# One modulation unit taken from before the sample attention, and one added among the gate-up chunks

**Trace summary.** How to read it: one execution, slowest core, us unless ns; L and a number is a source line. 1 busy time by engine, 2 the same in 40 slices (tenths; PEclk the granted TensorE clock), 3 DMA queues, 4 the chain that set the end, 5 groups by cost and what they waited for, 6 DMA issues and landing times.

```text
span 1455.9 us, 29242 instructions
## 1 busy us (share of the span) xinstructions
PE 1313.6 (90%) x11923; PEld 1171.8 (80%) x11923; DVE 892.4 (61%) x1208; ACT 631.1 (43%) x690; POOL 217.9 (15%) x170
## 2 busy tenths in 40 slices
PE   4899799757877989999997999997999999999996
PEld 2788545336765678999997999995999999999995
DVE  2565733363435355554465667484788888988886
ACT  1454223321331133333223052333677778778773
POOL 0000134100000100000653013160101120120220
PEclk9999989788987989999998999997899999999997
DMA  8566699535223234445333434344699999999995
GB/s 330 214 225 226 237 368 390 200 117 231 111 99 156 109 144 179 157 158 188 120 127 145 170 130 140 131 181 166 241 340 377 358 357 356 383 368 351 364 375 237
DMA packets 52783, 336.91 MB, mean 231 GB/s; under 512 B 6464, under 2 KB 6608, under 8 KB 23440
## 3 DMA queue, kind: packets, MB, share of 16 engines
q1 hardware_dynamic: 42048, 295.21, 53.6%
q0 software_dynamic: 10640, 40.32, 8.2%
HBM read 323.77 MB, written 11.73 MB: 230 GB/s over the span
## 4 chain that ended last, share of the span: by engine, by line
PE 73%; issue 9%; DVE 8%; DMA 4%; ACT 3%; DVEq 1%; POOL 1%; POOLq 0%; SPq 0%; ACTq 0%
PE ps L345 35%; PE ps L2571 5%; PE ps L2573 5%; PE ps L2572 5%; PE ps L357 2%; PE ps L507 2%; DMA ring<-in_w_mod 1%; PE ps L1083 1%; PE ps L2538 1%; PE ps L1658 1%; PE ps L1666 1%; PE ps L1122 1%; PE ps L1758 1%; ACT wexp L334 1%; ACT wsplit L334 1%
## 5 line engine op out<-in xcount | busy, mean ns | idle before, releaser
L2498 DVE TENSOR_TENSOR wexp<-ring,wexp 128x2816 fp32r<-128x2816 f32 x98 | 300.7, 3088 | 47.6 <-ACT wexp L334 47.5
L334 ACT ACTIVATE wexp<-ring 128x2816 fp32r<-128x2816 f32 x98 | 249.5, 2553 | 23.3 <-DMA ring<-in_exp_w 14.3
L345 PE MATMUL ps<-hx_hi,wsplit 128*128 128x320 f32 x1088 | 250.8, 314 | 5.3 <-DVE wsplit L1916 2.7
L345 PEld LDWEIGHTS ps<-hx_hi,wsplit 128*128 128x128 f32 x1088 | 185.1, 189 | 14.2 <-issue 9.2
L334 ACT ACTIVATE wsplit<-ring 128x2048 fp32r<-128x2048 f32 (+1 forms) x60 | 119.7, 1996 | 120.0 <-PE ps L345 69.8
L2571 PE MATMUL ps<-wexp,xg_hi 128*128 128x352 f32 x512 | 169.1, 330 | 1.0 <-issue 0.2
L345 PE MATMUL ps<-hx_lo,wsplit 128*128 128x320 f32 x544 | 168.9, 310 | 0.0
L2573 PE MATMUL ps<-wexp,xg_lo 128*128 128x352 f32 x512 | 165.4, 323 | 0.0
L2572 PE MATMUL ps<-wexp,xg_hi 128*128 128x352 f32 x512 | 165.2, 323 | 0.0
L324 POOL TENSOR_TENSOR wsplit<-ring,wsplit 128x2048 fp32r<-128x2048 f32 (+1 forms) x16 | 86.4, 5399 | 339.6 <-ACT wsplit L334 339.6
L345 PE MATMUL ps<-wexp,he_hi 128*128 128x256 f32 x704 | 128.6, 285 | 0.0
(11 more groups left out here) (423 smaller groups left out, 2344.1 us busy)
## 6 DMA issues: line engine op xcount, KB each, us to landing
ring<-in_exp_w SPq DMA_DIRECT2D x102, 1408.0 KB, 8.4
ring<-in_w_mod SPq DMA_DIRECT2D x48, 1024.0 KB, 7.7
ring<-in_ffn_gu SPq DMA_DIRECT2D x22, 1024.0 KB, 4.8
arena<-in_cache_k SPq DMA_DIRECT2D x64, 256.0 KB, 5.7
arena<-in_cache_v POOLq DMA_DIRECT2D x64, 256.0 KB, 5.7
ring<-in_w_in_o SPq DMA_DIRECT2D x16, 1024.0 KB, 4.8
ring<-in_w_in_e SPq DMA_DIRECT2D x13, 1024.0 KB, 5.4
ring<-in_ffn_down SPq DMA_DIRECT2D x8, 1408.0 KB, 6.0
```

The lines of the kernel that those rows point to most:

```text
L334: return nc.scalar.activation(out, in_, ACT.Copy)
L345: mm = nc.tensor.matmul(out, u, v, start=first and p == 0, stop=last and p == 2)
L2498: eng.tensor_tensor(lo, ring[:, expert_slot(j), :], hi.bitcast(F32), ALU.subtract).then_inc(lo_exp, 1)
```

**Timings so far.**

| what | value |
|---|---|
| time, median of 3 runs | 1453.79 us (1450.86 to 1463.43) |
| profiled execution, its own time | 1457.76 us |
| profiled execution, span | 1455.9 us |
| TensorE busy | 1313.6 us (90%) |
| VectorE busy | 892.4 us (61%) |
| ScalarE busy | 631.1 us (43%) |
| GpSimd busy | 217.9 us (15%) |
| HBM read and written | 323.77 MB and 11.73 MB, 230 GB/s over the span |
| chain that ended last | PE 73%, issue 9%, DVE 8%, DMA 4%, ACT 3% |

**Task.**

```python
mod = jax.nn.silu(c) @ p['w_mod'][i] + p['b_mod'][i]
sh1, sc1, g1, sh2, sc2, g2 = jnp.split(mod[:, None, :], 6, axis=-1)
hn = _rmsnorm(x, p['norm1_g'][i]) * (1.0 + sc1) + sh1
...
x = x + g1 * mix
hn = _rmsnorm(x, p['norm2_g'][i]) * (1.0 + sc2) + sh2
...
x = x + g2 * ffn
```

**Change tried.** Unit 4 no longer stands between the first projection and the sample attention. The recurrence computes units 4 to 9 in the places of 5 to 10, and the gate-up chunks carry units 10 and 11, the second one among chunks 4 to 7 as the first is among chunks 0 to 3.

```diff
-N_MOD_A, N_MOD_B, N_MOD_GU = 2 * 4, 9 * 4, 1 * 4
+N_MOD_A, N_MOD_B, N_MOD_GU = 2 * 4, 8 * 4, 2 * 4
 N_MOD_IN = 2
-N_MOD_ATTN = 3 * 4
+N_MOD_ATTN = 2 * 4
...
-FIRST_GU, UNITS_GU = 9, 1
+FIRST_GU, UNITS_GU = 8, 2
 GU_ORDER = []
 for _i in range(UNITS_GU):
     _c = 4 * _i
...
     def rwkv_prep_tensor(pe):
         pe.wait_ge(rp["gates"], 1)
         pe.wait_ge(rwkv_in, 64)
-        pe.wait_ge(mod_ready, 4 + 1 + 1)
...
-        mod_tensor(pe, G_MOD1, 3, 5)
+        mod_tensor(pe, G_MOD1, 2, 4)
...
-        mod_tensor(pe, G_MOD1, 4, 6)
+        mod_tensor(pe, G_MOD1, 3, 5)
...
-    MOD_TILE = (5, 6, 7)
+    MOD_TILE = (4, 5, 6)
...
             if item == ("in", 8):
                 first_keys(sp)
-        phase(G_MOD1 + N_MOD_ATTN - 4, 4, a["w_mod"], N_MOD_A + N_MOD_ATTN - 4)
         other_keys(sp)
         phase(G_MOD1 + N_MOD_ATTN, 2 * 4, a["w_mod"], N_MOD_A + N_MOD_ATTN)
...
         in_e_scalar(act)
-        mod_scalar(act, G_MOD1, 2, 4)
         sattn_newvalues(act, 0, 0)
...
         sattn_queries(dve, 1, 0)
-        mod_vector(dve, 4)
         sattn_max(dve, 0, 0)
...
         in_e_tensor(pe)
-        mod_tensor(pe, G_MOD1, 2, 4)
+        pe.wait_ge(mod_ready, 4 + 1)
         sattn_scores(pe, 0, 0)
-        pe.wait_ge(mod_ready, 4 + 1 + 1)
         sattn_tensor(pe, 0, True, True)
```

More of the change, by code:

```diff
@@ L1287, in rwkv_prep_scalar @@
         nc.scalar.activation(sub_rows, sub_rows, ACT.Sqrt).then_inc(sub["root"], 1)
-        mod_scalar(act, G_MOD1, 3, 5)
+        mod_scalar(act, G_MOD1, 2, 4)
         act.wait_ge(rp["prep"], 1)
         exps_scalar(0)
-        mod_scalar(act, G_MOD1, 4, 6)
+        mod_scalar(act, G_MOD1, 3, 5)
     def rwkv_prep_tensor(pe):
@@ L1359, in rwkv_prep_vector @@
                                 ALU.mult)
-        mod_vector(dve, 5)
+        mod_vector(dve, 4)
         scaled_vector(dve, 0)
         scaled_r_vector(dve, 0)
-        mod_vector(dve, 6)
+        mod_vector(dve, 5)
         nc.vector.memset(stV[:, :, :], 0.0)
@@ L1629, in first_products @@
                 pe.wait_ge(sub["done"], 1)
-                pe.wait_ge(mod_ready, 4 + 2 + 2)
+                pe.wait_ge(mod_ready, 3 + 2 + 2)
         for k, r, c in BLOCKS:
@@ L1810, in rwkv_post_scalar @@
         nc.scalar.activation(post_rows, post_rows, ACT.Sqrt).then_inc(po["root"], 1)
-        mod_scalar(act, G_MOD1, 8, 8 + 2, 6)
+        mod_scalar(act, G_MOD1, 7, 7 + 2, 6)
     def rwkv_post_tensor(pe):
@@ L1830, in rwkv_post_tensor @@
         head_sums(post_sq, 4).then_inc(po["sum"], 1)
-        mod_turn(pe, 7 + 2)
-        mod_sums(pe, G_MOD1, 8, 8 + 2, 6)
+        mod_turn(pe, 6 + 2)
+        mod_sums(pe, G_MOD1, 7, 7 + 2, 6)
         pe.wait_ge(po["scale"], 1)
-        pe.wait_ge(modrow_ready, 8 + 2 + 1)
+        pe.wait_ge(modrow_ready, 7 + 2 + 1)
         head_cast(post_rows, 4).then_inc(po["cast"], 1)
         pe.wait_ge(mix_ready, 1)
-        mod_turn(pe, 8 + 2, 6)
+        mod_turn(pe, 7 + 2, 6)
     def rwkv_post_vector(dve):
@@ L1855, in rwkv_post_vector @@
                                 ALU.add).then_inc(po["var"], 1)
-        mod_vector(dve, 7 + 2)
+        mod_vector(dve, 6 + 2)
         dve.wait_ge(po["root"], 1)
@@ L1869, in rwkv_post_vector @@
         nc.vector.tensor_tensor(yT, yT, gg[:, :, :], ALU.mult).then_inc(mix_ready, 1)
-        mod_vector(dve, 8 + 2, 6)
+        mod_vector(dve, 7 + 2, 6)
     def rwkv_scalar(act):
```

**Outcome.** Run time went up by 0.72%.

The changed kernel took 1468.88 us (median of 20 runs, 1464.52 to 1475.91), the kernel before 1458.7 us on the same chip (median of 20, 1450.86 to 1466.46). The ratio is 1.0072, interval 1.0056 to 1.0088: 10.5 us slower (8.2 to 12.8). The profiled execution took 1470.06 us, its span is 1468.1 us.

The account below looks back on a forecast made before the run. The prediction took full DMA to bound the attention from 175 us and TensorE the gate-up chunks. It summed -3.5 + 6.7, some 3 us slower, from 1453.8 to about 1457 us; predicted 1456.5 us, range 1449 to 1462 us.

Parts of the forecast that it names:

- a gain of 3.5 us: Between first projection and sample attention: without the unit, scores start about 5.2 us earlier; 3.5 us gained, between 2.7 and 5.2.
- a cost of 6.7 us: Second unit among the gate-up chunks, on TensorE's path: four products 4.2 us, 2.4 us idle, two short transposes; about 6.7 us.
- within 1%: Whole kernel: time changes by no more than 1% either way; chance 0.95, against 0.02 faster and 0.03 slower.
- the unit's last 1 MB: Before the attention: of the unit's 4 MB only the last chunk displaces cache pages, 2.7 us at 388 GB/s.
- the thinner stretch before 175 us: DMA just before the attention, at 285 GB/s: filling it adds perhaps one more us to the gain.
- Its products: Second unit among the gate-up chunks: four products of 1.04 us on TensorE, 4.2 us.
- The wait: Gate-up chunks: the second unit repeats the first unit's wait for a late chunk load, 2.4 us idle on TensorE.
- The strongest way to the other side: Attention held by computation: all 5.2 us come through, full clock 1.8 us longer, second unit costs 4.6 us; about 1451.5 us.

**Why the prediction was wrong.**

**The main cause.** The change is slower because a modulation unit among the gate-up chunks is paid in full on the busiest engine, and the place that it left was worth nothing that the times show. With the second unit added to the kernel before and nothing removed, the time rose by 9.5 us (ratio 1.0065, 1.004 to 1.009); with the unit before the attention removed and none added, it did not move (0.9998, 0.9971 to 1.0025, or -0.3 us, between -4.2 and +3.6 us); the whole change cost 10.5 us (1.0072, 1.0056 to 1.0088).

**The direction was right, the size was not.** The forecast was some 3 us slower, 1456.5 us with a range of 1449 to 1462 us, as a gain of 3.5 us against a cost of 6.7 us; "within 1%" was the likeliest case and is what happened. The direction came out because the cost outweighs the gain whether or not there is one. The base moved as well: the three runs known beforehand had a median of 1453.79 us, twenty runs give 1458.7 us. But the difference itself was 10.5 us and not 3.2 us. Of the 7.3 us between, some 3.2 us are the gain that did not come, some 2.8 us the cost that was set too low, and 1.3 us are left over; each is uncertain by 3 us or more.

**The step that failed first: a gain of 3.5 us at the attention.** It was argued that nothing runs in that place but the unit's own loads and products, that the unit's last 1 MB displaces cache pages, 2.7 us at 388 GB/s, and that the thinner stretch before 175 us would fill up. It did not fill: from 168 to 175 us the DMA engines went from 285 to 156 GB/s. SyncE issued the second sample's keys there at the same pace with the unit and without it, one page each 1.1 to 1.2 us, and no other cache page was issued before the first values. For something else does run in that place: VectorE's last token shift, and GpSimd issues the first cached values only after it, at 173.72 us with the unit and 173.45 us without it, eight pages at 1.2 us each; the first sample can't be finished before the last of them lands. So TensorE, with its scores 5.5 us early, waited until 187.97 us for values, and then ran them at a lower granted clock (a mean of 0.67 from 185 to 195 us; 6.61 us for the 16 products that took 3.65 us before). After one sample 1.0 us of lead was left. It stayed at 1.0 us up to the sixth sample's turn, for both kernels took 10.4 us a sample; at the first recurrence product it was 0.4 us. With the unit removed alone the lead after the first sample was 1.9 us, and in the changed kernel with another load order among the gate-up chunks, whose scores started at 170.27 us, that sample ended 1.2 us later than in the kernel before. In the three executions without the unit and without other edits of the attention, the first recurrence product came at 275.3, 277.1 and 277.9 us, in the two with it at 278.3 and 278.7 us: about 1.7 us on average, against 3.5 us forecast. Even that does not show in the times: from there to the gate-up the same five executions differ by up to 6.6 us, with no order by whether the unit was there (238 and 243 us with it; 239, 240 and 244 us without). A second comparison of times, the changed kernel against the kernel before with one unit more, puts the removal at +1.0 us; together with the -0.3 us that makes +0.4 us, give or take 2.9 us (an estimate that treats the intervals as independent).

The Trainium skill, "DMA: Bandwidth & Descriptors", section "Anatomy of one DMA — SWDGE (gpsimd) path", gives a transfer issued from GpSimd a fixed 2.0 us plus its bytes at 436 GB/s. By that, an estimate for a cache page of 256 KB is 2.6 us. The trace does not agree for a loaded queue: from issue to landing the median of these pages is 5.7 us.

**The other term: a cost of 6.7 us was probably too low, by 2 to 3 us.** With the unit added alone it measured 9.5 us, between 5.8 and 13.1 us, so the time by itself does not exclude 6.7 us. Its products were sized rightly: with the load order changed so that nothing waits, the four chunks with the unit took 32.8 us against 28.2 us without one, 4.6 us. The wait was foreseen (2.4 us, worked out from times in the trace of before, where the idle time itself is 2.7 us; in the changed kernel it measured 2.7 us, and 1.9 us in the kernel before with one unit more). What was left out is what follows the wait: the chunk after it ran at a mean granted clock of 0.81, between the levels of 1.2 and 2.4 GHz, and took 8.84 us instead of 7.04 us. This does not happen in every execution: the row that the forecast took the wait from showed 7.30 us for the chunk behind it, at full clock, and so did the execution with one unit more, where the whole unit cost 6.7 us to the tenth. That agreement is luck: it is the fastest of that kernel's ten executions (1462.7 us against a median of 1467.9 us). With the clock loss the unit cost 8.9 us in the changed kernel and 9.1 us in the changed kernel with the next weights held back. Changing the second unit's load order, which removes both the wait and the slow chunk, took 4.3 us out of the stage and 4.2 us out of the time (ratio 1.0043, 1.0019 to 1.0067; its interval overlaps that of the changed kernel).

**What the profiled spans add.** The two differ by 12.2 us, and only the 8.9 us of the second unit belong clearly to the change. The +3.0 us of the first unit's chunks is one execution's slow load (8.76 us) and slow chunk (8.84 us): from the first gate-up chunk to chunk 4 the other kernels with that unit unchanged took 37.0 to 38.5 us, the kernel before 38.1 us and the changed one 41.1 us. The +1.5 us of the down projection are a slow stretch of the same kind: after an idle time of 2.2 us its first 8 us ran at a mean granted clock of 0.79 and its 528 products took 79.2 us, where in the kernel before, after the same idle time, they ran at 1.00 and took 77.7 us. The kernel before with one unit more and the changed kernel with the other load order show it too; the kernel with the removal alone and both kernels with the next weights held back do not. The last 2.4 us were not traced to a place.

**The clock may have a larger part, which is not shown.** Over the 31 executions of the kernel before that were measured beside four of the experiments, the time falls as the mean granted clock rises (correlation -0.84, about 1 us for each 0.001). That mean is 0.937 there, 0.934 with the unit removed alone as with one added alone, and 0.932 in the changed kernel. By that slope, as an estimate, some 3, 3 and 5 us of the times go with a lower clock. So the removal may have gained near 3 us that a lower clock took back, as it did in the first sample; no run separates the two.

**The strongest way to the other side** was that all 5.2 us come through because the attention is held by its computation. In the kernel before that was nearly so for the first sample: TensorE had no wait for values there. Without the unit the values came last at once, and the removal alone left the time where it was. A wait that ends last in the old trace says nothing of what stands right behind it.

**What to carry to other kernels.**

Before pricing the removal of a wait, look for the next input that the waiting engine will need and when that one is issued: here it was the cached values, whose first issue lay 4.2 us behind the scores' new start and did not depend on what was removed. Work whose loads fell into idle DMA time ahead of a stage with full DMA was nearly free where it stood; moved into a stage where TensorE hardly rests, it was paid in full. A late load there cost its wait and, in some executions, a slow stretch behind it, so when small products are put between large ones, spread them so that the last large chunk's load does not queue behind theirs.

**What was not expected of the hardware.**

GpSimd needed 1.22 us from one 256 KB page to the next, though each issue shows 0.54 us: eight pages take 9 us to issue, more than the 5.7 us that one takes to land. The same 48 products took 7.04 us in a steady run. The seven traces hold ten places where TensorE waited for a gate-up chunk behind a unit's last products: after seven of these waits the chunk took 7.3 us at a granted clock of 1.00, after three 8.8 us at 0.81. The length of the wait does not sort them. Waits of 2.7 us in the kernel before and 2.8 us in three others were followed by the full clock, one of 2.7 us in the changed kernel and one of 2.8 us in the changed kernel with the next weights held back by the lower one; in that last execution the first unit's wait, 2.8 us too, was not. So the price of such a wait can't be read from one execution.
